# Order of the last products, the last scatter and the first halves' squares at the end of a decoder trunk

## What was changed

On TensorE the four products that scatter LAST_Y move from ahead of the last products (STEP_Y, SPARE) to behind them. On ScalarE the evacuation of STEP_Y moves ahead of the first square, and on VectorE that of SPARE moves ahead of the first half's multiply. The mean of the first halves' squares plus epsilon (SUMV), two one-column operations of ScalarE, becomes one of VectorE, behind both multiplies; the semaphore counts follow.

```diff
-            act.wait_ge(s.half_added, 1)
-            square(0, 0, SS).then_inc(s.final_sq, 1)
             act.wait_ge(s.y_ps, n * 4 + 4)
             nc.scalar.activation(LAST_Y2[:, 0:T], STEP_Y[:, 0:T], ACT.Copy, scale=WS[:, 1:2]).then_inc(s.y_hi, 1)
-            act.wait_ge(s.half_added, 2)
-            square(1, 0, SS).then_inc(s.final_sq, 1)
+            for t in range(TT):
+                act.wait_ge(s.half_added, t + 1)
+                square(t, 0, SS).then_inc(s.final_sq, 1)
...
-            act.wait_ge(s.final_sq, TT)
-            for t in range(TT):
-                nc.scalar.activation(SUMV[:, t:t + 1], SS[:, t:t + 1], ACT.Identity, bias=EPSV, scale=1.0 / D).then_inc(s.final_sq, 1)
             for t in range(TT):
                 act.wait_ge(s.o_ps, count * 4 + (2 * GROUPS - 1 + t))
                 square(t, 1, MAXV).then_inc(s.final_sq, 1)
-                act.wait_ge(s.final_sq, 2 * TT + t + 1)
+                act.wait_ge(s.final_sq, TT + t + 1)
+                if t == 0:
+                    act.wait_ge(s.final_root, 1)
...
-            dve.wait_ge(s.final_g_ready, 2)
-            dve.wait_ge(s.final_sq, 1)
-            link(first_half(0))
             dve.wait_ge(s.last_ps, 1)
             V.tensor_scalar(LAST_Y2[:, T:2 * T], SPARE[:, 0:T], WS[:, 1:2], None, ALU.mult).then_inc(s.y_split, 1)
-            dve.wait_ge(s.final_sq, 2)
-            link(first_half(1))
+            dve.wait_ge(s.final_g_ready, 2)
+            for t in range(TT):
+                dve.wait_ge(s.final_sq, t + 1)
+                link(first_half(t))
...
+            V.tensor_scalar(SUMV[:, 0:TT], SS, 1.0 / D, EPS, ALU.mult, ALU.add).then_inc(s.final_root, 1)
             for t in range(TT):
-                dve.wait_ge(s.final_root, t + 1)
+                dve.wait_ge(s.final_root, t + 2)
...
                 scatter_half(n, 0, 1)
-                pe.wait_ge(s.y_split, n * 4 + 3)
-                for t in range(TT):
-                    lhs = SELT[:, 1, t * P:(t + 1) * P]
-                    mm(ACC[2 * t][:, :], lhs, LAST_Y[:, 0, :], start=False, stop=False, skip_group_check=True)
-                    mm(ACC[2 * t][:, :], lhs, LAST_Y[:, 1, :], start=False, stop=True, skip_group_check=True).then_inc(s.half_added, 1)
                 for position, _, _ in tiles(n, 1)[:-1]:
                     arrived(position, 2)
                 pe.wait_ge(s.last_quarter, 16)
...
                 last_product(STEP_Y[:, 0:T], slice(512, 768), 1).then_inc(s.y_ps, 1)
                 last_product(SPARE[:, 0:T], slice(768, 1024), 1).then_inc(s.last_ps, 1)
+                pe.wait_ge(s.y_split, n * 4 + 3)
+                for t in range(TT):
+                    lhs = SELT[:, 1, t * P:(t + 1) * P]
+                    mm(ACC[2 * t][:, :], lhs, LAST_Y[:, 0, :], start=False, stop=False, skip_group_check=True)
+                    mm(ACC[2 * t][:, :], lhs, LAST_Y[:, 1, :], start=False, stop=True, skip_group_check=True).then_inc(s.half_added, 1)
```

## The program it belongs to

```python
def rmsnorm(x, g):
    xf = x.astype(jnp.float32)
    y = xf * lax.rsqrt(jnp.mean(xf * xf, axis=-1, keepdims=True) + NORM_EPS)
    return (y * g.astype(jnp.float32)).astype(x.dtype)
...
    def ffn(args):
        xb, e = args
        return (jax.nn.silu(xb @ w1[e]) * (xb @ w3[e])) @ w2[e]

    out = lax.map(ffn, (rows.reshape(n_blk, MOE_ROW_BLOCK, d), blk_e)).reshape(p_rows, d)
    y = out[dest] * sw[:, None].astype(out.dtype)
    return jax.ops.segment_sum(y, st, num_segments=t)
...
    h = x
    for l in range(DEPTH):
        ...
        h = h + hierarchical_moe(hn, ...)
    return rmsnorm(h, final_g)
```

## Where the time went without the edit

| what | value |
|---|---|
| median of three runs | 463.69 us |
| profiled execution, its own time | 462.99 us |
| its span | 461.2 us |
| TensorE busy | 441.4 us (96%) |
| VectorE busy | 269.3 us (58%) |
| ScalarE busy | 187.2 us (41%) |
| granted TensorE clock, mean | 0.998 |
| HBM read | 140.11 MB |
| share of TensorE in the chain that ended last | 67% |

### Its profile

The page is one execution under the profiler, slowest core; times in us unless marked ns, Lnnn a source line. Parts: engine busy times, 40 slices in busy tenths (PEclk is TensorE's granted clock), DMA queues, the critical chain, the costliest instruction groups (busy, mean ns, idle before and its releaser), DMA issues.

```text
span 461.2 us, 8808 instructions
## 1 busy us (share of the span) xinstructions
PE 441.4 (96%) x3567; PEld 346.0 (75%) x3567; DVE 269.3 (58%) x526; ACT 187.2 (41%) x354; POOL 38.4 (8%) x36
## 2 busy tenths in 40 slices
PE   8999999999999999999999999999997999998984
PEld 6999899899999999998876647566564665664432
DVE  3759667899999987867468262513527523412023
ACT  6654557556555546654474023131130231211114
POOL 1010000222222331410010000000000000000000
PEclk9999999999999999999999999999999999999999
DMA  8992546878745366797797799999999999999992
GB/s 272 295 296 94 183 151 206 290 254 295 276 142 169 118 226 233 279 353 222 274 357 282 284 426 418 414 426 392 421 424 421 419 423 419 421 419 421 419 361 99
DMA packets 56572, 141.74 MB, mean 307 GB/s; under 512 B 8684, under 2 KB 40659, under 8 KB 44755
## 3 DMA queue, kind: packets, MB, share of 16 engines
q1 hardware_dynamic: 56242, 141.10, 81.0%
q10 hardware_dynamic: 288, 0.07, 0.1%
HBM read 140.11 MB, written 1.05 MB: 306 GB/s over the span
## 4 chain that ended last, share of the span: by engine, by line
PE 67%; SPq 20%; DMA 5%; DVE 3%; issue 2%; ACT 2%; ACTq 0%; DVEq 0%
SPq L552 17%; PE bank L1700 12%; PE bank L1702 11%; PE bank L1701 11%; PE bank L2066 8%; DMA part_words<-in_w_exp_down 4%; PE bank L2110 4%; SPq L647 2%; PE bank L1931 2%; PE bank L1933 2%; PE bank L1677 2%; PE bank L1932 2%; DMA expert_slots<-in_w_in 1%; SPq L639 1%; PE bank L1762 1%
## 5 line engine op out<-in xcount | busy, mean ns | idle before, releaser
L1700 PE MATMUL bank<-act_hi,w_parts 128*128 128x256 f32 x384 | 110.0, 286 | 0.7 <-DVE w_parts L1056 0.5
L1702 PE MATMUL bank<-act_lo,w_parts 128*128 128x256 f32 x384 | 107.8, 281 | 0.0
L1701 PE MATMUL bank<-act_hi,w_parts 128*128 128x256 f32 x384 | 107.7, 281 | 0.0
L1056 DVE TENSOR_TENSOR w_parts<-expert_slots,w_parts 128x1024 fp32r<-128x1024 f32 (+4 forms) x63 | 80.1, 1299 | 17.5 <-ACT w_parts L738 17.4
L2066 PE MATMUL bank<-expert_slots,merged_t 128*64 128x256 f32 (+1 forms) x608 | 78.8, 380 | 1.7 <-ACT merged_t L949 0.9
L1700 PEld LDWEIGHTS bank<-act_hi,w_parts 128*128 128x128 f32 x384 | 72.7, 189 | 2.9 <-issue 1.6
L1701 PEld LDWEIGHTS bank<-act_hi,w_parts 128*128 128x128 f32 x384 | 72.4, 188 | 0.1
L1702 PEld LDWEIGHTS bank<-act_lo,w_parts 128*128 128x128 f32 x384 | 72.4, 189 | 0.0
L738 ACT ACTIVATE w_parts<-expert_slots 128x1024 fp32r<-128x1024 f32 (+4 forms) x63 | 62.0, 1020 | 25.1 <-issue 13.3
L2066 PEld LDWEIGHTS bank<-expert_slots,merged_t 128*64 128x64 f32 (+1 forms) x608 | 46.3, 124 | 20.9 <-issue 4.0
L2066 PE MATMUL bank<-scratch,merged_t 128*32 128x256 f32 (+1 forms) x224 | 50.2, 380 | 0.0
(11 more groups left out here) (323 smaller groups left out, 761.8 us busy)
## 6 DMA issues: line engine op xcount, KB each, us to landing
expert_slots<-in_w_exp_down SPq DMA_DIRECT2D x20, 1024.0 KB, 15.5
expert_slots<-in_w_exp_gate SPq DMA_DIRECT2D x19, 1024.0 KB, 10.6
expert_slots<-in_w_exp_up SPq DMA_DIRECT2D x19, 1024.0 KB, 12.2
expert_slots<-in_w_gate SPq DMA_DIRECT2D x16, 1024.0 KB, 5.9
expert_slots<-in_w_in SPq DMA_DIRECT2D x7, 1024.0 KB, 5.6
scratch<-in_w_exp_gate SPq DMA_DIRECT2D x7, 1024.0 KB, 23.5
scratch<-in_w_exp_up SPq DMA_DIRECT2D x7, 1024.0 KB, 26.5
part_words<-in_w_exp_gate SPq DMA_DIRECT2D x6, 1024.0 KB, 15.3
```

Source lines behind the costliest of these rows:

```text
L1056: ins = V.tensor_tensor(part_slice(WL, q, where), raw, f32(part_slice(WH, q, where)), ALU.subtract)
L1700: mm(dst, wh, xh, start=first, stop=False)
L1701: mm(dst, wl, xh, start=False, stop=False)
L1702: return mm(dst, wh, xl, start=False, stop=last)
```

## Forecast, written ahead of the run

The prediction took one chain of TensorE products, evictions, squares, roots and the store to set the end. Gains of 0.6, then 0.1 us were lost on ScalarE and VectorE: store 0.1 to 0.2 us later, 463.8 us, range 463.1 to 464.6.

## Measured

New time over old: 1.0023, so close to no change.

The changed kernel is slower by a little: the ratio to the kernel before is 1.0023 (95% interval 1.0012 to 1.0034), medians 465.14 against 464.10 us, 20 runs of each. On the 463.69 us of before that is 464.8 us, or 1.1 us more. The profiled execution took 464.35 us with a span of 462.5 us, against 461.2 us before. PE is busy for 440.6 us, DVE for 269.5 us, ACT for 186.9 us, so the work is the same.

A forecast was written before the change was run, and what follows sets the result against it.

The forecast's parts named there:

- no change: Whole kernel: the case that the time stays the same, chance 0.73, beside faster 0.12 and slower 0.15.
- the last products start near 449.9 instead of 450.48 ... 0.6 us gained: TensorE's 32 last products: start near 449.9 once the weights land, end near 451.85 instead of 452.45, 0.6 us gained.
- The closing products: TensorE's four closing products, behind the moved ones: end at 454.07 and 454.93 instead of 454.17 and 455.02, 0.1 us gained.
- ScalarE and VectorE: Squares, two multiplies, then mean at 455.1; the first root waits for it, 455.1 instead of 454.92.
- The way to the other side: Strongest slower case: both last loads land only at 450.45, TensorE idles 1.6 us, tail slips 0.8 to 1.0 us, 464.7 us.

## Looking back

### Why the prediction was wrong

Forecast were 463.8 us, a range of 463.1 to 464.6, and "no change" with 0.73. Measured was a ratio of 1.0023 (1.0012 to 1.0034), 464.8 us on the time of before, just outside and on the slow side. Below, "last products" are the 32 products of columns 512 to 1023 in the last step.

**Main cause.** The changed kernel is slower because the first root waits for VectorE: the mean of the squares stands behind both first-half multiplies, and those now run late, since the scatter they depend on was put behind the last products. ScalarE waited 0.73 us for it. With the mean moved between the multiplies and nothing else, the ratio fell from 1.0023 to 1.0005, and in a second comparison on one chip from 1.0024 to 1.0002 (465.50 to 464.49 us). Each pair of intervals overlaps a little, but the trace shows the same size: the way from the start of the last products to the store fell by 0.69 us, from 7.28 to 6.59. Nothing pays for it, because the last products could not start earlier: their weights land only then, 4.5 to 5.0 us behind the start of the first columns' products in all six profiles with whole loads, and the old order, with weights there in time, comes to them at 4.64 us.

**The step that failed: "the last products start near 449.9 instead of 450.48 ... 0.6 us gained".** It rested on an estimate, from the falling load rate, that the two last 256 KB loads land near 449.8 and 450.4. Both were mis-sized by 0.5 us in the very trace they were made from: the first was issued at 440.0 and took 10.3 us, so it landed at 450.3, just ahead of the 450.48 at which the old order came to it, and the second was issued at 441.2, took 9.7 us and landed at 450.9. In the kernel after the first landed at 450.78, the products started at 450.91, and TensorE stood idle for 1.92 us. Against the start of the first columns' products the new order started 0.24 us later, not 0.6 earlier. That 0.24 us is no price of the order: over four profiles of the new order the distance is 4.61 to 4.99 us, with the landing, around the 4.74 of before. The rate of a slice sums over all loads in flight and does not tell which of them has landed. The Trainium skill, in Perfetto Trace Analysis, section DMA Instruction — HWDGE (DVE, Sync), says that the profiled duration of a DMA instruction leaves out the movement of the data, and that all the engines' increments must have arrived for the wait to end. By that, the trace agrees: the issue took 1.04 us, the landing 10.3.

**What the order gains where the weights are there.** With the last five loads cut to 16 of 128 partitions, so that the weights are there, the new order started the last products 2.98 us behind the first columns' products against 4.64 us in the old order, and reached the store 0.72 us sooner. The gain that the order can have is real; the time at which the weights land takes it away. This is read from one profile of each kernel; the medians, 463.78 and 464.71 us, point the same way, but the intervals of the two ratios overlap.

**The closing products, which add columns 512 to 1023 to the tokens: gain of 0.1 us forecast.** This followed from the start and fell with it. In the kernel after the last one ends at 455.69, 4.78 us behind the start of the last products. The forecast had 5.03 us here, 0.25 too many.

**ScalarE and VectorE: mean ready at 455.1, root right behind.** The chain was right: squares, two multiplies, mean, root. From the start of the last products to the root it forecast 5.2 us; 5.37 were measured. The multiplies ended 4.84 us behind that start, where the forecast had 4.95; but the mean was ready 0.44 us behind them and not 0.25, as VectorE stood idle for 0.27 us ahead of it, and the root followed 0.09 us later. Before it was 4.44 us. The two errors add up: 463.8 plus about 0.8 for the start (450.91 less the 0.19 us by which the stretch itself began later, against 449.9) plus 0.17 is 464.8, the measured time.

**The way to the other side.** "Both last loads land only at 450.45 ... the gain of 0.6 us is lost ... 464.7 us" is nearly what happened: the idle time was 1.92 us. It had no chance of its own and its time lay outside the stated range, though the rows of the two landings would have decided it.

**What each part of the change costs.** ScalarE's first square of a second column half (columns 512 to 1023) and its first root split the tail behind the last products. In the kernel before, the square starts 3.72 us behind the start of the last products and the root 0.72 us later. With TensorE's old order and the rest of the change, the square starts at 3.27 us, so the new lists of ScalarE and VectorE gain 0.45 us; the root then waits 0.71 us for the mean, and the tail is 0.24 us longer than before. With TensorE's new order as well, the square starts at 3.96 us, as four more products stand ahead of the closing ones: 0.69 us lost. The place of the mean costs another 0.69, since the root comes at 5.37 us, and at 4.68 with the mean between the multiplies. So 0.69 and 0.69 less 0.45 make the 0.94 us behind the last products. The root waits for the mean about as long in either order of TensorE (0.71 and 0.73 us); in the old one the earlier squares hide most of it. By an estimate from these rows, TensorE's old order with the new lists and the mean between the multiplies would bring the root about 0.45 us earlier than before; no run tried it. These are readings of one profile each. The times (1.0004, 0.9987 to 1.0021, with TensorE's old order; 1.0005, 0.9993 to 1.0016, with the mean between the multiplies) agree with them, but their intervals are too wide to price the small parts.

Open: why the changed kernel's times also spread further upward (to 467.4 us against 465.6 before, 20 runs each). The lower clock told of below may be part of it; no run was made to settle this.

### What to carry to other kernels

Before moving work out of a gap, read when the load that ends the gap lands: its issue time plus its own issue-to-landing row, not the load rate. Work that fills a wait for data is free where it stands, and moved behind the data it is in series. An operation of one column that another engine waits for belongs in the list right behind its own inputs, not behind longer work that merely comes before it in the source.

### What the runs showed of the hardware

In one profile of the new product order (with the mean between the multiplies) a wait of TensorE was followed by a lower clock, which cost 1.67 us more. TensorE was busy throughout 448.0 to 449.6 us, nearly idle from 449.6 to 451.5, and was then granted 0.53 of its clock, so mostly the 1.2 GHz level, from 451.5 to 455.1: the 32 last products took 3.60 us instead of 1.93, and the first root came 6.34 instead of 4.68 us behind their start. After that the clock was back at 1.00, that is 2.4 GHz. Three other profiles of the new order, with 1.92, 1.60 and 1.56 us of idling, kept 1.00, so an idle time of this length does not always bring it. The Trainium skill, in TensorE: Matmul & The Clock Gate, section What's actually happening, says that a monitor sets the clock by how busy the array has been of late; this profile agrees, with 0.53 behind 1.9 idle us, while the three others show no change behind theirs.

Loads with fewer bytes did not help their neighbours: with the last five loads cut to 16 partitions, the load issued ahead of them, of unchanged size, still took 19.3 us from issue to landing in both kernels, against 18.3 to 19.8 in the six profiles with whole loads, and TensorE waited about 1.5 us for it instead of 0.53. The small loads themselves, of 32 KB, took 8.5 to 9.7 us, against 9.6 to 10.7 for 256 KB. No run tells why.
